# Gated convolution read straight from PSUM, and attention work spread two items a step over steps 8 to 15

### Which function is being tuned?

```python
b_gate, c_gate, hc = jnp.split(cv, 3, axis=-1)
u = c_gate * hc                       # input of the short convolution
...
ctx = jnp.concatenate([prev, u], axis=1)
y = conv(ctx, w)                      # width 3, one filter per channel
conv = b_gate * (y + bias)            # also returned: ctx[:, -2:]
...
c = rmsnorm(conv, gain[ATTN_DIM:])
h = x + concatenate([rmsnorm(attn, gain[:ATTN_DIM]), c]) @ w_out
...
# PEER, for every token: 8 heads x 16 experts of 16384
act = gelu(einsum("td,trkd->trk", n, u_tab[eidx]))
out = einsum("trk,trkd->td", g * act, v_tab[eidx])
```

### Which lines change?

The h blocks are no longer copied out of PSUM by ScalarE: VectorE multiplies them into u where they lie in banks 4 to 7, so that the next late block waits for VectorE (`ch_ev`) and VectorE for the block's last quarter (`rc_used`). The convolution of each half moves one step ahead on VectorE: the first from behind step 4 to behind step 3, the second from behind step 7 to behind step 6, and what follows it (transposes, sums, norm, scale) moves one step ahead too. In steps 0 to 6 TensorE takes the quarter of the late block ahead of the weighted v tile instead of behind it. Items 0 to 15 go two to each of steps 8 to 15 and item 16 to step 16; before, items 0 to 8 went three to each of steps 8 to 10, items 9 to 13 one to each of steps 11 to 15, and 14 to 16 to step 16.

```diff
--- before.py
+++ after.py
@@ -173,11 +173,6 @@
     sq_q = buf(Z0 + 6656, 4, 192)
     sq_c = buf(Z0 + 2048, 8, 192)
     u_rows = buf(ZC0, 512)
-
-    def h_hold(j, x):
-
-        return (buf(Z0 + 3584, 4, 192)[:, x, 0:128], buf(Z0 + 3584, 4, 192)[:, x, 128:192]) if j else (conv_P(4 + x), conv_S(4 + x))
-
     x_root = buf(S0 + 1240, 192)
     hist = buf(S0 + 1432, 8, 18)
     cwT = buf(S0 + 1576, 4, 8)
@@ -277,9 +272,7 @@
 
         if k < 8:
             return ()
-        if k < 11:
-            return tuple(range(3 * (k - 8), 3 * (k - 8) + 3))
-        return (k - 2,) if k < 16 else (14, 15, 16) if k == 16 else (k,)
+        return (2 * (k - 8), 2 * (k - 8) + 1) if k < 16 else (k,)
 
     def by_sample(ap, n):
 
@@ -976,9 +969,9 @@
         def late_out(b):
 
             kind, j = LATE[b]
+            if kind == "h":
+                return
             act.wait_ge(rc_used, 4 * b + 4)
-            if kind == "b" and j:
-                act.wait_ge(ch_ev, 1)
             if kind == "q" and j:
                 act.wait_ge(sums_mm, 1)
             if kind == "c":
@@ -992,10 +985,9 @@
                     act.activation(qkT[:, c, 128:256], src_P, ACT.Copy)
                     act.activation(qsT[:, :, c, :], by_sample(src_S, NT), ACT.Copy)
                     ins = act.activation(sq_q[:, s, :], bank[4 + s][:, 0:192], ACT.Square)
-                elif kind in "bh":
-                    dst_P, dst_S = h_hold(j, s) if kind == "h" else (conv_P(c), conv_S(c))
-                    act.activation(dst_P, src_P, ACT.Copy)
-                    ins = act.activation(dst_S, src_S, ACT.Copy)
+                elif kind == "b":
+                    act.activation(conv_P(c), src_P, ACT.Copy)
+                    ins = act.activation(conv_S(c), src_S, ACT.Copy)
                 else:
                     act.activation(u_ext[:, s, 2:130], src_P, ACT.Copy)
                     ins = act.activation(by_sample(u_ext[:, s, 130:210], NT + 2)[:, :, 2:NT + 2], by_sample(src_S, NT), ACT.Copy)
@@ -1017,19 +1009,19 @@
 
             if k == 1:
                 root(stats[:, 212:228], stats[:, 228:244])
-            if k == 5:
+            if k == 4:
                 u_rows_out(0)
             if k < 7:
                 late_out(k + 1)
-            if k == 7:
+            if k == 6:
                 act.wait_ge(cv_done, 2)
                 for c in range(8):
                     act.activation(sq_c[:, c, 0:128], conv_P(c), ACT.Square)
                     ins = act.activation(sq_c[:, c, 128:192], conv_S(c), ACT.Square)
                 ins.then_inc(sqc_ready, 1)
+            if k == 7:
+                root(stats[:, 244:246], stats[:, 246:248])
                 u_rows_out(1)
-            if k == 8:
-                root(stats[:, 244:246], stats[:, 246:248])
 
         pick_exp(0)
         late_out(0)
@@ -1055,7 +1047,7 @@
                     stage_rows(k // SSTEP + 1)
                 if s == SSTEP - 1:
                     spread_staged(k // SSTEP + 1)
-            if k < 9:
+            if k < 8:
                 late_behind(k)
             for v in items[1:]:
                 before_gelu(v)
@@ -1540,14 +1532,14 @@
             if j:
                 dve.wait_ge(ut_mm, 1)
             dve.wait_ge(chan_in, 16 * 6)
-            dve.wait_ge(cz_ev, 5 if j == 0 else 8)
+            dve.wait_ge(cz_ev, 4 if j == 0 else 6)
             dve.tensor_copy(u_ext[:, :, 0:2], hist[:, 4 * j:4 * j + 4, 0:2])
             for x in range(4):
                 ins = dve.tensor_copy(by_sample(u_ext[:, x, 130:210], 2), by_sample(hist[:, 4 * j + x, 2:18], 2))
+            dve.wait_ge(rc_used, 20 if j == 0 else 32)
             for x in range(4):
-                h_P, h_S = h_hold(j, x)
-                for u, src in ((u_ext[:, x, 2:130], h_P),
-                               (by_sample(u_ext[:, x, 130:210], NT + 2)[:, :, 2:NT + 2], by_sample(h_S, NT))):
+                for u, src in ((u_ext[:, x, 2:130], bank[4 + x][:, 0:128]),
+                               (by_sample(u_ext[:, x, 130:210], NT + 2)[:, :, 2:NT + 2], by_sample(bank[4 + x][:, 128:192], NT))):
                     ins = dve.tensor_tensor(u, src, u, ALU.mult)
             step(ins)
             dve.sem_inc(ch_ev, 1)
@@ -1585,8 +1577,8 @@
             step(ins)
             dve.sem_inc(scaled, 1)
 
-        late = {1: head_norm, 2: lambda: scale_heads(0), 3: lambda: scale_heads(1), 4: lambda: late_conv(0),
-                7: lambda: late_conv(1), 8: conv_norm, 9: scale_conv}
+        late = {1: head_norm, 2: lambda: scale_heads(0), 3: lambda: (scale_heads(1), late_conv(0)),
+                6: lambda: late_conv(1), 7: conv_norm, 8: scale_conv}
 
         extra = {2: lambda: (gate_rms(), hT_out(0)), 3: lambda: hT_out(1),
                  6: lambda: prompt_y(0), 9: lambda: prompt_y(1), 12: lambda: prompt_y(2)}
@@ -2050,8 +2042,10 @@
             if q == 0:
                 if b == 0:
                     pe.wait_ge(xnT_in, 16)
+                elif LATE[b - 1][0] == "h":
+                    pe.wait_ge(ch_ev, LATE[b - 1][1] + 1)
                 else:
-                    pe.wait_ge(cz_ev, b)
+                    pe.wait_ge(cz_ev, sum(kind != "h" for kind, _ in LATE[0:b]))
             pe.wait_ge(rc_in[f % 3], 16 * (f // 3 + 1))
             for x in range(4):
                 for k in range(4):
@@ -2097,7 +2091,7 @@
             ins.then_inc(sums_mm, 1)
 
         late = {0: lambda: head_sums(0), 1: lambda: head_sums(1), 2: lambda: head_roots(0), 3: lambda: head_roots(1),
-                5: lambda: u_turn(0)}
+                4: lambda: u_turn(0), 7: lambda: (u_turn(1), conv_sums())}
 
         for q in range(4):
             late_quarter(0, q)
@@ -2106,15 +2100,12 @@
                 late[k]()
             if k < 7:
                 for j in range(4):
+                    late_quarter(k + 1, j)
                     if j == 0:
                         pe.wait_ge(diag_ready, k + 1)
                     weighted_tile(k, j)
-                    late_quarter(k + 1, j)
                 continue
             if k == 8:
-                u_turn(1)
-                conv_sums()
-            if k == 9:
                 pe.wait_ge(roots_set, 2)
                 root_rows(bank[2], 0, 246, 247).then_inc(roots_mm, 1)
             for v in items_of(k):
```

### What does the profiler show before the change?

One profiled execution on the slowest core, in us unless ns is written; L12 is line 12 of the kernel. 1 busy time (PEld: TensorE's weight loads), 2 busy tenths in 40 slices (PEclk: granted clock), 3 DMA queues, 4 the chain that ended last, 5 costly groups with the idle time before them and its releaser, 6 DMA issues.

```text
span 2629.3 us, 21422 instructions
## 1 busy us (share of the span) xinstructions
PE 1707.7 (65%) x8331; PEld 931.0 (35%) x8331; DVE 1146.6 (44%) x2124; ACT 332.0 (13%) x726; POOL 907.7 (35%) x644
## 2 busy tenths in 40 slices
PE   7599998997888676788687433332233233577677
PEld 3244576487777445633266200000000000122224
DVE  1001123105444664454443466656564775544442
ACT  1000123001000232210110110101101012101002
POOL 0000000003223343422343455665665665655430
PEclk9799896988989776678789666566656655787788
DMA  9683452667999789999999899999999999999996
GB/s 317 203 296 95 147 188 96 229 220 306 383 398 390 292 327 380 390 329 383 372 414 379 352 419 421 422 422 421 422 421 422 421 422 418 401 416 416 417 417 218
DMA packets 228649, 907.12 MB, mean 345 GB/s; under 512 B 29749, under 2 KB 54197, under 8 KB 144614
## 3 DMA queue, kind: packets, MB, share of 16 engines
q0 software_dynamic: 92160, 671.13, 62.1%
q1 hardware_dynamic: 136174, 233.79, 25.5%
q10 hardware_dynamic: 216, 0.86, 0.1%
HBM read 893.70 MB, written 14.52 MB: 345 GB/s over the span
## 4 chain that ended last, share of the span: by engine, by line
DMA 47%; PE 41%; DVE 4%; ACT 3%; issue 2%; POOL 2%; SPq 0%; DVEq 0%; ACTq 0%; PEldq 0%; POOLq 0%
DMA arena<-in_peer_v,arena 31%; PE bank L1668 8%; PE bank L2043 5%; DMA arena<-in_w_in 5%; PE bank L2058 5%; DMA arena<-in_peer_u,arena 4%; DMA arena<-in_peer_wq 3%; DMA arena<-in_w_out 2%; PE bank L1732 2%; PE bank L1860 2%; PE bank L1836 2%; PE bank L1993 2%; PE bank L2163 2%; PE bank L1973 1%; DMA arena<-in_state_win 1%
## 5 line engine op out<-in xcount | busy, mean ns | idle before, releaser
L1465 DVE CUSTOM_DVE_ANT_0 arena<-arena 128x2048 f32<-128x2048 f32 x320 | 730.3, 2292 | 613.2 <-DMA arena<-in_peer_u,arena 609.4
L2043 PE MATMUL bank<-arena 128*32 128x512 f32 x2560 | 456.7, 824 | 676.0 <-DVE arena L1474 513.8
L665 POOL DMA_INDIRECT arena<-in_peer_u,arena x320 | 546.6, 1708 | 877.6 <-DVEq L1444 630.2
L670 POOL DMA_INDIRECT arena<-in_peer_v,arena x320 | 361.0, 1128 | 762.5 <-PE bank L2043 733.3
L2043 PEld LDWEIGHTS bank<-arena 128*32 128x32 f32 x2560 | 68.7, 127 | 1017.3 <-DVE arena L1474 525.3
L1668 PE MATMUL bank<-arena 128*128 128x512 f32 (+2 forms) x544 | 220.1, 565 | 37.4 <-DMA arena<-in_w_in 32.0
L2058 PE MATMUL bank<-arena 128*128 128x192 f32 x1024 | 190.9, 349 | 14.6 <-DMA arena<-in_w_in 13.9
L2058 PEld LDWEIGHTS bank<-arena 128*128 128x128 f32 x1024 | 182.4, 205 | 41.3 <-DMA arena<-in_w_in 21.0
L1668 PEld LDWEIGHTS bank<-arena 128*128 128x128 f32 (+1 forms) x544 | 102.8, 210 | 151.6 <-issue 118.6
L961 ACT ACTIVATE arena<-arena 128x4 f32<-128x4 f32 x80 | 16.9, 211 | 875.8 <-DVE arena L1465 875.7
L2163 PE MATMUL bank<-arena 128*128 128x512 f32 x256 | 121.3, 632 | 0.0
(11 more groups left out here) (245 smaller groups left out, 1523.8 us busy)
## 6 DMA issues: line engine op xcount, KB each, us to landing
arena<-in_w_in SPq DMA_DIRECT2D x22, 2048.0 KB, 13.0
arena<-in_w_in SPq DMA_DIRECT2D x32, 1024.0 KB, 14.4
arena<-in_w_out SPq DMA_DIRECT2D x8, 2048.0 KB, 8.0
arena<-in_peer_wq SPq DMA_DIRECT2D x8, 2048.0 KB, 8.0
arena<-in_w_out SPq DMA_DIRECT2D x16, 1024.0 KB, 14.5
arena<-in_peer_wq SPq DMA_DIRECT2D x16, 1024.0 KB, 23.1
arena<-in_ple_gate SPq DMA_DIRECT2D x32, 512.0 KB, 15.6
arena<-in_ple_gate SPq DMA_DIRECT2D x6, 2048.0 KB, 12.5
```

The source lines that it names most:

```text
L665: pool.indirect_dma_start(u_row[j], None, I["peer_u"][0], bass.IndirectOffsetOnAxis(idx[:, i, c + j:c + j + 1], 0)).then_inc(u_in[j], 16)
L670: pool.indirect_dma_start(v_row[j], None, I["peer_v"][0], bass.IndirectOffsetOnAxis(idx[:, i, c + j:c + j + 1], 0)).then_inc(v_in[j], 16)
L1465: dve.tensor_tensor_reduce(out=u_row[j], in0=u_row[j], in1=rep_of(i), scale=1.0, scalar=0.0, op0=ALU.mult, op1=ALU.add, accum_out=a4[:, pa ...
L2043: ins = pe.matmul(bank[i % 2][32 * q:32 * q + 32, :], diag[:, k % 2, j, :], v_row[j][:, 512 * q:512 * q + 512], start=(s == 0 and j == 0), ...
```

### How fast was the old version?

| | before |
|---|---|
| median of 3 runs | 2631.08 us (2628.72 to 2637.86) |
| the profiled execution | 2631.08 us, span 2629.3 us |
| PE / DVE / ACT / POOL busy | 1707.7 / 1146.6 / 332.0 / 907.7 us |
| moved by DMA | 907.12 MB, 345 GB/s over the span |
| late blocks (L2058) | 603.0 to 871.1 us |
| chain that ended last, largest shares | DMA 47%, PE 41%, DVE 4% |

### Did it help?

New time over old: 1.0133, so slower.

| | before | after |
|---|---|---|
| median | 2634.16 us (4 runs) | 2667.73 us (4 runs, 2664.52 to 2675.07) |
| ratio | 1 | 1.0133 (95%: 1.0102 to 1.0164) |
| the profiled execution's span | 2629.3 us | 2672.9 us |
| granted clock, mean | 0.77 | 0.768 |

The change makes the kernel slower by 1.3%, about 34 us by the medians. The page of the kernel after, parts 1 and 4: the busy times hardly differ from before, and the chain has moved further to DMA.

A forecast was written before the change was run, and what follows sets the result against it. In steps 0 to 16 transfers were taken to set the pace as long as gathers are issued early. The terms summed as 2631 + 10 + 2 = 2643 us; the forecast was 2642 us, range 2619 to 2664.

The forecast's parts named there:

- VectorE held at step 4: Step 4: dot products wait behind the first convolution until block 4's projection ends, the queue runs dry, about 10 us lost.
- The same hold at step 7: Step 7: weighted rows come about 18 us later, but step 8 sheds the same convolution; net perhaps 2 us lost.
- the 12 us forecast for the convolution: Steps 4 and 7: the losses from VectorE's new order, 10 us and 2 us, added to 2631 us.
- The new table relieves steps 8 to 10 and 16 and loads steps 13 and 14: Steps 8 to 16: two items a step relieve some steps and load others with sample items long on TensorE; counted nothing.
- The rival that was priced: From 871 to 960 us: spreading items recovers most of 27 us and outweighs the stall, giving 2618 us; faster had 0.23.
- Copies, quarters, end: ScalarE's dropped copies are off the path, quarters ahead of tiles gain nothing, and nothing behind step 16 gives the loss back.

### Why the prediction named the right way and the wrong size

The main cause of the measured 34 us (2634.16 to 2667.73 us) is the item table's last two packed steps: items 12 to 15, the samples' attention, two each in steps 14 and 15. With the new table alone in the kernel before, the time rose by 21 us (2633.95 to 2654.88 us, ratio 1.0103); with only the items from step 14 on put back in the kernel after, it fell by 20 us to 2647.37 us. The other 12 us are the convolution's new place in the order: with the old table put back in the kernel after it took 2645.92 us against 2633.95 (ratio 1.0054), and with that order put back too it was level with the kernel before (2628.73 us, ratio 0.9983, interval 0.9963 to 1.0003). Below, a step's lag is how much later than in the kernel before VectorE built the step's diagonal of weights.

- **VectorE held at step 4: right.** The prediction let the dot products of step 4 wait behind the convolution, start near 782 us and give the diagonal near 792 us, with about 10 us lost. They came at 784.4 and 793.9 us; TensorE waited 13.9 us, and two steps later 10.0 us of lag were left.
- **The same hold at step 7, with 2 us left of it because step 8 sheds the convolution: right in kind, too small.** In the trace after, the lag rose from 10.0 us at step 6 to 22.9 at step 7 and fell to 13.3 at step 9, some 3 us net; but step 8 also had one item less there. With the old table put back the lag went from 6.9 over 21.1 to 15.2 us, some 8 us net. So it is partly luck that the 12 us forecast for the convolution agree with the 12 us of the medians, whose interval reaches from 8 to 21 us.
- **The new table relieves steps 8 to 10 and 16 and loads steps 13 and 14 with two long sample items each, counted as nothing on balance: this is the step that failed.** The term left at zero was 20 to 21 us, and the steps that cost it were 14 and 15, as the last sample item is in step 15. The profile before had what was needed to expect a cost: a step moves eight tiles, 8.4 MB, which at the 402 GB/s of the stretch around step 4 take 21 us, and the steps with one sample item took 24.0 to 32.0 us from diagonal to diagonal (the five from step 11 to step 16). They were already longer than their gathers, so a second item had no transfer left to hide behind. Packed, the time from step 14's diagonal to step 15's was 65.5 us instead of 24.0, and from 1040 to 1160 us the transfers fell to 215 GB/s, where before they ran at 352.
- **Why a packed step starves the queue.** TensorE does a step's items ahead of its weighted rows, and only these give the v tiles free; there is one set of four. So between two weighted rows at most eight tiles can move (four v tiles of the next step and four u tiles of the one after), however long the items take. GpSimd stood 31.5, 32.1 and 33.1 us ahead of the v gathers of steps 14 to 16, where before it stood 13.1, 12.0 and 7.4 us. ScalarE's order adds to it: it does the first item of a step ahead of the gelu, so in step 15 VectorE waited 48.2 us for the gelu (7.9 before). TensorE was at its items until then, but the dot products of step 16 came late, and the u gathers of step 17 waited 7.0 us for them. No run changed ScalarE's order alone, so its share is not known.
- **The load inside the packed step: a part, not the cause.** Item 14 needs values whose load may start only when item 13 has used the former ones; in step 15 TensorE waited 18.3 us for it. With the loads of the second to fourth pair left out the kernel took 2660.36 us, only 7 us less, and the two intervals overlap. Nor does the wait come from packing alone: with the old table put back TensorE waited 18.1 us for the same load, in step 16, where the kernel before waited 7.5.
- **The rival that was priced, up to 27 us regained by spreading the items over the starved stretch: it did not come.** From 871 to 960 us the queue did move more, 28.3 MB instead of 24.8, and step 13's diagonal was 13 us early; but an item less had been done by then (ten instead of eleven), and the next step took the lead back. With items 0 to 11 spread and the rest as before, the kernel was level with the one with the old table (2647.37 and 2645.92 us, both with the convolution moved).
- **Copies, quarters, end: right as far as shown.** ScalarE's dropped copies and the quarters of the projections put ahead of the weighted tiles gave together nothing that can be told from noise: the kernel with both, but with the old table and the old order of the convolution, took 2628.73 us (ratio 0.9983). Whether one gains what the other costs is open. Nothing behind step 16 gave the loss back: the lag stayed at 44 to 47 us from step 18 on.

### What carries over to other kernels?

When side work is hung between the steps of a stream of gathers, share it out by its length, not by its count: an item fits in a step only as far as the step's transfers outlast what the engines already do there. Compare each step's length with its bytes over the rate of a full queue; here steps of 24 to 32 us against 21 us of transfers left no room. A lead at one step is a gain only if the same work has been done by then: here a lead of 13 us went with one item put off, and was gone a step later. And an instruction that waits for another engine belongs behind whatever gives buffers free: VectorE's wait for the projection cost 12 us ahead of its dot products and nothing that could be told behind them.

### What did the runs show of the hardware?

The same load of one pair of samples' past values (1.08 MB on SP's queue) took very different times from its first issue to TensorE's resuming. In the kernel after it took 12.8 us for the third pair (1078.7 to 1091.5), with the last gather started at 1077.0; there TensorE also waited for the probabilities that VectorE scales, which were done at 1091.4, while the load's last packet ended at 1090.6. For the fourth it took 22.3 us (1108.7 to 1131.0), with eight gathers, 8.4 MB, started on GpSimd's queue from 1109.9 to 1118.8. In the kernel before, that load took 15.3 us (1091.0 to 1106.3), with its gathers spread from 1094.9 to 1107.9. The packets of the two queues tell why. From the DMA view of the kernel after (queue, packets, MB, share of 16 engines; q0 is GpSimd's gathers, q1 SP's loads), first from 1119 to 1129 us, with gathers and load at work, then from 1087 to 1089, with hardly a gather left:

```profile
q0 software_dynamic: 497, 3.66, 88.1%
q1 hardware_dynamic: 497, 0.50, 14.4%
```
```profile
q1 hardware_dynamic: 711, 0.68, 103.6%
q0 software_dynamic: 7, 0.03, 4.0%
```

Side by side the two queues moved the same number of packets, 497 each in 10 us, but the gathers' packets held 7.4 KB on average and the load's 1.0 KB, so the load got 50 GB/s of 416; almost alone it moved at 340 GB/s. With the new table alone in the kernel before, the counts were 552 and 547 from 1096 to 1107 us. The Trainium skill, page "DMA: Bandwidth & Descriptors", section on queues, rings and completion order, says that each DMA engine takes turns between the queues that have work, a packet at a time; the equal counts agree with it. No run varied the gathers or the size of the load's packets alone.
